# Gated delta rule inside a transformer layer: diagonal blocks of 32 tokens solved on VectorE, two levels of products after them

## The diff under test

The blocks solved row by row have 32 tokens in place of 16 (`BASE` 5 in place of 4). There are 32 blocks in each direction, so the solver works on 64 partitions in place of 128, in 31 steps of two instructions in place of 15. Its rows are dealt to slots 6 to 12 in place of 6 to 9. Sending, fetching and spreading of the solved blocks come three slots later (slots 13, 14 and 16). The level of block size 16 is gone; the levels of 32 and 64 stay in slots 17 to 22. The blocks, the system and the solved blocks lie in three buffers of the level stage in place of one, with the waits that go with it; the first mask of a level on GpSimd goes from slots 3 and 4 to 15 and 16.

```diff
 LEVELS = 7
 
-BASE = 4
+BASE = 5
 EDGE = 2 ** BASE
+NBK = P // EDGE
...
@@ -110,7 +111,7 @@
     put("bit", np.concatenate([(part >> s) & 1 for s in range(LEVELS)], 1))
     put("nobit", np.concatenate([1 - ((part >> s) & 1) for s in range(LEVELS)], 1))
     put("mlow", (part < free[:, :64]) & ((part >> 4) == (free[:, :64] >> 4)))
-    put("own16", (part >> 4) == np.arange(P // 16)[None, :])
+    put("own", (part >> BASE) == np.arange(NBK)[None, :])
     put("last", np.repeat(part == P - 1, P, 1))
     put("first", np.repeat(part == 0, P, 1))
...
@@ -839,13 +840,17 @@
         et = sb("inverse_T_side", [P, TT, P])
         ml = sb("M_level_T", [P, TT, P])
 
-        flat_d = d_[:, :, :].rearrange("p a t -> p (a t)")
-        EE = EDGE * EDGE
-        blocks, system, solved = flat_d[:, 0:EE], flat_d[:, EE:2 * EE], flat_d[:, 2 * EE:3 * EE]
-        update, own = flat_d[:, 3 * EE:3 * EE + 64], flat_d[:, 3 * EE + 64:3 * EE + 64 + TT * EDGE]
+        EE, NS = EDGE * EDGE, TT * NBK
+        blocks, system, solved = (a[:, :, :].rearrange("p a t -> p (a t)") for a in (et, d_, ml))
+        update = sb("update", [P, TT * EDGE])
+        own = update
+
+        UP = 2 * (LEVELS - BASE)
+        FT = UP + 2
+        START = 14 + 3 * (BASE - 4)
         square = lambda a: a.rearrange("p (j i) -> p j i", i=EDGE)
         scratch = io["y"].rearrange("n d -> (n d)")
-        blocks_dram, solved_dram = scratch[0:64 * EE], scratch[64 * EE:192 * EE]
+        blocks_dram, solved_dram = scratch[0:NS * EE], scratch[NS * EE:3 * NS * EE]
         SOLVE = 2 * EDGE + 3
         u_ = sb("inverse_T_beta", [P, 2, 2, P])
         at = sb("A_T_side", [P, 2, 2, P])
...
@@ -908,7 +913,7 @@
         tok = lambda t: slice(META + P * t, META + P * (t + 1))
         real = lambda t: slice(P * t, P * (t + 1))
         batch = lambda b: slice(NI * b, NI * (b + 1))
-        level_of = lambda t: ((t - 14) // 3 + BASE, (t - 14) % 3) if 14 <= t < 14 + 3 * (LEVELS - BASE) else (0, 0)
+        level_of = lambda t: ((t - START) // 3 + BASE, (t - START) % 3) if START <= t < START + 3 * (LEVELS - BASE) else (0, 0)
 
...
             def send_blocks(h):
                 sp.wait_ge(l_d, 2 * h + 2)
-                dst = blocks_dram.rearrange("(t b j i) -> b j t i", b=TT, j=EDGE, i=EDGE)
-                for b in range(TT):
+                dst = blocks_dram.rearrange("(t b j i) -> b j t i", b=NBK, j=EDGE, i=EDGE)
+                for b in range(NBK):
                     at = slice(EDGE * b, EDGE * b + EDGE)
                     sp.dma_start(dst[b, :, :, :], lt[at, :, at]).then_inc(blocks_out, 16)
 
             def fetch_blocks(h):
-                sp.wait_ge(blocks_out, 16 * TT * (h + 1))
+                sp.wait_ge(blocks_out, 16 * NBK * (h + 1))
                 if h:
-                    sp.wait_ge(xs, 6 * h)
+                    sp.wait_ge(pr, UP * h)
                 for d in range(2):
-                    sp.dma_start(blocks[64 * d:64 * d + 64, :], blocks_dram.rearrange("(p n) -> p n", n=EE)).then_inc(blocks_in, 16)
+                    sp.dma_start(blocks[NS * d:NS * d + NS, :], blocks_dram.rearrange("(p n) -> p n", n=EE)).then_inc(blocks_in, 16)
 
             def send_solved(h):
                 sp.wait_ge(solve, SOLVE * h + 2 * EDGE + 2)
                 dst = solved_dram.rearrange("(d p n) -> d p n", d=2, n=EE)
-                sp.dma_start(dst[0, :, :], solved[0:64, :]).then_inc(solved_out, 16)
-                sp.dma_start(dst[1, :, :], system[64:P, :]).then_inc(solved_out, 16)
+                sp.dma_start(dst[0, :, :], solved[0:NS, :]).then_inc(solved_out, 16)
+                sp.dma_start(dst[1, :, :], system[NS:2 * NS, :]).then_inc(solved_out, 16)
 
             def fetch_solved(h):
                 sp.wait_ge(solved_out, 32 * (h + 1))
-                back = solved_dram.rearrange("(e b i c) -> b i e c", b=TT, i=EDGE, c=EDGE)
-                for b in range(TT):
-                    sp.dma_start(blocks[EDGE * b:EDGE * b + EDGE, :].rearrange("p (e c) -> p e c", c=EDGE), back[b, :, :, :])\
+                back = solved_dram.rearrange("(e b i c) -> b i e c", b=NBK, i=EDGE, c=EDGE)
+                for b in range(NBK):
+                    sp.dma_start(blocks[EDGE * b:EDGE * b + EDGE, 0:2 * TT * EDGE].rearrange("p (e c) -> p e c", c=EDGE), back[b, :, :, :])\
                         .then_inc(solved_in, 16)
 
             order = list(loads)
...
@@ -996,9 +1001,9 @@
                         send_blocks(i - 1)
                     if b and t == 4:
                         fetch_blocks(i - 1)
-                    if b and t == 10:
+                    if b and t == 13:
                         send_solved(i - 1)
-                    if b and t == 11:
+                    if b and t == 14:
                         fetch_solved(i - 1)
                     if f and t == 4:
                         h = i - 3
...
@@ -1107,26 +1112,26 @@
                 ins.then_inc(turned, 1)
 
             def level_x(h, k, bt):
-                pe.wait_ge(ml_d, 6 * h + 2 * (k - BASE) + bt + 1)
-                pe.wait_ge(d_d, 6 * h + 2 * (k - BASE) + bt + 1)
+                pe.wait_ge(ml_d, UP * h + 2 * (k - BASE) + bt + 1)
+                pe.wait_ge(d_d, UP * h + 2 * (k - BASE) + bt + 1)
                 if k == BASE:
                     pe.wait_ge(kt_in, 2 * h + bt + 1)
                     pe.wait_ge(k_log, 3 * min(h + 2, GH))
                 else:
-                    pe.wait_ge(x_cp, 6 * h + 2 * (k - 1 - BASE) + bt + 1)
-                    pe.wait_ge(ft_up, 8 * h + 2 * (k - BASE) + bt + 1)
+                    pe.wait_ge(x_cp, UP * h + 2 * (k - 1 - BASE) + bt + 1)
+                    pe.wait_ge(ft_up, FT * h + 2 * (k - BASE) + bt + 1)
                 for j in range(NI):
                     ins = pe.matmul(quad(BX[bt])[:, j, :], ml[:, NI * bt + j, :], d_[:, NI * bt + j, :], start=True, stop=True,
                                     skip_group_check=True)
                 ins.then_inc(xs, 1)
 
             def level_p(h, k, bt):
-                pe.wait_ge(x_cp, 6 * h + 2 * (k - BASE) + bt + 1)
-                pe.wait_ge(et_d, 6 * h + 2 * (k - BASE) + bt + 1)
+                pe.wait_ge(x_cp, UP * h + 2 * (k - BASE) + bt + 1)
+                pe.wait_ge(et_d, UP * h + 2 * (k - BASE) + bt + 1)
                 if k == BASE:
                     pe.wait_ge(vt_in, 2 * h + bt + 1)
                 else:
-                    pe.wait_ge(f_up, 6 * h + 2 * (k - BASE) + bt + 1)
+                    pe.wait_ge(f_up, UP * h + 2 * (k - BASE) + bt + 1)
                 for j in range(NI):
                     n = NI * bt + j
                     if k < LAST:
...
@@ -1492,11 +1497,13 @@
                 step = lambda n: v.wait_ge(solve, SOLVE * h + n)
                 v.wait_ge(blocks_in, 32 * (h + 1))
                 beta = keep["beta_block"][:, h, :]
-                every = lambda a: a.unsqueeze(1).to_broadcast([64, EDGE, EDGE])
-
-                v.tensor_tensor(square(system[0:64, :]), square(blocks[0:64, :]), every(beta[0:64, :]), ALU.mult).then_inc(solve, 1)
-                v.tensor_tensor(square(system[64:P, :]), square(blocks[64:P, ::-1]), every(beta[64:P, ::-1]), ALU.mult).then_inc(solve, 1)
+                every = lambda a: a.unsqueeze(1).to_broadcast([NS, EDGE, EDGE])
+
+                v.tensor_tensor(square(system[0:NS, :]), square(blocks[0:NS, :]), every(beta[0:NS, :]), ALU.mult).then_inc(solve, 1)
+                v.tensor_tensor(square(system[NS:2 * NS, :]), square(blocks[NS:2 * NS, ::-1]), every(beta[NS:2 * NS, ::-1]), ALU.mult).then_inc(solve, 1)
                 step(2)
+
+            ROWS_AT = (0, 5, 10, 14, 18, 22, 26, EDGE - 1)
 
 
             def solve_rows(h, lo, hi):
@@ -1505,31 +1512,31 @@
                     step = lambda m: v.wait_ge(solve, SOLVE * h + m)
                     if j == 0:
                         v.wait_ge(unit, 2 * h + 2)
-                    part = update[:, 0:n * (j + 1)].rearrange("p (i c) -> p i c", c=j + 1)
+                    part = update[0:2 * NS, 0:n * (j + 1)].rearrange("p (i c) -> p i c", c=j + 1)
                     step(2 + 2 * j)
-                    v.tensor_tensor(part, square(system)[:, j, j + 1:EDGE].unsqueeze(2).to_broadcast([P, n, j + 1]),
-                                    square(solved)[:, j, 0:j + 1].unsqueeze(1).to_broadcast([P, n, j + 1]), ALU.mult).then_inc(solve, 1)
+                    v.tensor_tensor(part, square(system)[0:2 * NS, j, j + 1:EDGE].unsqueeze(2).to_broadcast([2 * NS, n, j + 1]),
+                                    square(solved)[0:2 * NS, j, 0:j + 1].unsqueeze(1).to_broadcast([2 * NS, n, j + 1]), ALU.mult).then_inc(solve, 1)
                     step(3 + 2 * j)
-                    below = square(solved)[:, j + 1:EDGE, 0:j + 1]
+                    below = square(solved)[0:2 * NS, j + 1:EDGE, 0:j + 1]
                     v.tensor_tensor(below, below, part, ALU.subtract).then_inc(solve, 1)
 
             def turn_back(h):
                 v.wait_ge(solve, SOLVE * h + 2 * EDGE)
 
```

(76 more changed lines are left out.)

## The program it belongs to

```python
m = jnp.where(strict, jnp.einsum('bhnid,bhnjd->bhnij', kb, k) * decay, 0.0)
rhs = jnp.concatenate([v * beta[..., None], kb * jnp.exp(gc)[..., None]], axis=-1)
sol = lax.linalg.triangular_solve(jnp.eye(C, dtype=q.dtype) + m, rhs, left_side=True,
                                  lower=True, unit_diagonal=True)
u, w = sol[..., :dv], sol[..., dv:]
...
def step(S, inp):
    u_c, w_c, a_c, qd_c, kd_c, gl_c = inp
    v_new = u_c - jnp.einsum('bhcd,bhde->bhce', w_c, S)
    o_c = jnp.einsum('bhcd,bhde->bhce', qd_c, S) + jnp.einsum('bhij,bhje->bhie', a_c, v_new)
    S = S * gl_c[..., None, None] + jnp.einsum('bhcd,bhce->bhde', kd_c, v_new)
    return S, o_c
```

## The kernel as it stood

| | before |
|---|---|
| median of 3 runs | 2400.31 us |
| profiled execution, its own time | 2400.91 us |
| its span in the trace | 2399.1 us |
| mean granted TensorE clock | 0.959 of full speed |
| PE busy | 2189.5 us (91%) |
| DVE busy | 1030.0 us (43%) |
| ACT busy | 641.9 us (27%) |
| POOL busy | 588.6 us (25%) |

### Its profile

One profiled execution on the slowest core, in us unless ns is written; L12 is line 12 of the kernel. 1 busy time (PEld: TensorE's weight loads), 2 busy tenths in 40 slices (PEclk: granted clock), 3 DMA queues, 4 the chain that ended last, 5 costly groups with the idle time before them and its releaser, 6 DMA issues. The chain is left out here.

```text
span 2399.1 us, 24475 instructions
## 1 busy us (share of the span) xinstructions
PE 2189.5 (91%) x8320; PEld 1312.9 (55%) x8320; DVE 1030.0 (43%) x2285; ACT 641.9 (27%) x1569; POOL 588.6 (25%) x721
## 2 busy tenths in 40 slices
PE   5999998779999898989968689999999979999987
PEld 3566665557666666666656434444444544444433
DVE  5444453566766767576764301021122423111116
ACT  3333342233444444444433300000000011111110
POOL 7212400022424343333334200030113112321110
PEclk9999998989999999999988889999999989999999
DMA  7302101111020202121110082220224258988835
GB/s 252 83 9 53 36 27 41 46 29 52 27 63 25 63 26 62 39 60 58 32 33 16 18 300 75 79 79 31 79 90 159 110 193 329 333 321 312 319 125 214
DMA packets 131089, 258.15 MB, mean 108 GB/s; under 512 B 71009, under 2 KB 92833, under 8 KB 117393
## 3 DMA queue, kind: packets, MB, share of 16 engines
q1 hardware_dynamic: 114432, 236.53, 28.8%
q0 software_dynamic: 16528, 20.00, 2.6%
HBM read 236.89 MB, written 38.44 MB: 115 GB/s over the span
## 5 line engine op out<-in xcount | busy, mean ns | idle before, releaser
L1036 PE MATMUL gdn_bank<-hT,w_head 128*128 128x347 f32 (+2 forms) x1408 | 487.6, 492 | 11.5 <-ACT gdn_raw L1228 5.0
L1036 PEld LDWEIGHTS gdn_bank<-hT,w_head 128*128 128x128 f32 x1408 | 262.0, 194 | 167.5 <-issue 62.6
L2393 PE MATMUL tail_bank<-tail_arena 128*128 128x512 f32 x544 | 243.8, 602 | 2.2 <-DVE tail_arena L2121 1.2
L2235 PE MATMUL tail_bank<-hT,tail_arena 128*128 128x512 f32 x512 | 225.2, 598 | 15.0 <-DMA tail_arena<-in_w_merge 15.0
L446 PE MATMUL front_bank<-hT,front_arena 128*128 128x347 f32 (+5 forms) x512 | 179.9, 497 | 0.0
L2235 PEld LDWEIGHTS tail_bank<-hT,tail_arena 128*128 128x128 f32 x512 | 98.0, 192 | 137.6 <-issue 121.5
L2393 PEld LDWEIGHTS tail_bank<-tail_arena 128*128 128x128 f32 x544 | 102.4, 193 | 120.0 <-issue 120.0
L1687 POOL TENSOR_TENSOR gdn_q_decayed<-gdn_k_q,gdn_decay_tiles 128x128 f32<-128x128 f32 x128 | 76.6, 619 | 293.4 <-ACT gdn_decay_tiles L1341 257.4
L1970 DVE SCALAR_TENSOR_TENSOR tail_arena<-tail_arena,tail_bank 128x512 f32<-128x512 f32 x32 | 20.6, 684 | 284.4 <-PE tail_bank L2253 275.9
L304 POOL DMA_DIRECT2D front_arena<-in_bias x192 | 102.0, 541 | 147.3 <-DVE front_arena L686 145.3
L446 PEld LDWEIGHTS front_bank<-hT,front_arena 128*128 128x128 f32 x512 | 95.2, 194 | 57.3 <-issue 26.9
(11 more groups left out here) (356 smaller groups left out, 3501.8 us busy)
## 6 DMA issues: line engine op xcount, KB each, us to landing
tail_arena<-in_w_gate_up SPq DMA_DIRECT2D x34, 2048.0 KB, 8.7
tail_arena<-in_w_down SPq DMA_DIRECT2D x34, 1024.0 KB, 11.9
w_head<-in_w_gdn SPq DMA_DIRECT2D x32, 512.0 KB, 4.2
tail_arena<-in_w_merge SPq DMA_DIRECT2D x16, 1024.0 KB, 5.1
tail_arena<-in_w_merge SPq DMA_DIRECT2D x16, 768.0 KB, 4.4
gdn_decay_rows<-s_rows SPq DMA_DIRECT2D x8, 1024.0 KB, 7.6
gdn_decay_tiles<-s_rows SPq DMA_DIRECT2D x128, 64.0 KB, 3.5
tail_arena<-s_y SPq DMA_DIRECT2D x8, 1024.0 KB, 11.9
```

What stands on the lines that cost most here:

```text
L1036: ins = pe.matmul(abank(n)[:, 0:hi - lo], w[:, ld % 2, c, :], hT[:, c, lo:hi], start=(c == 0), stop=(c == DC - 1))
L2235: ins = pe.matmul(bank[q][:, :], w_gate[:, DC * q + c, :], hT[:, c, META + HALF * k:META + HALF * k + HALF], start=(c == 0), stop=(c == DC ...
L2393: ins = pe.matmul(bank[2 + b % 2][:, :], xT[:, b % 2, c, :], w_up[b % RING][:, c, :], start=(c == 0), stop=(c == DC - 1))
```

## Forecast, written ahead of the run

VectorE was taken to bound slots 6 to 12, TensorE the later ones: 14 us growth less 4 to 5 back, net +9.5 us a head, +76 over eight, slightly more without projections: 2480 us, range 2446 to 2512.

## On the chip

The kernel now needs 2.0% more time.

The changed kernel took 2446.27 us (median of 4 runs, 2444.25 to 2453.45) against 2401.07 us for the kernel before (four executions here, in place of the three above): a ratio of 1.020, 95% interval 1.017 to 1.023, some 45 us slower.

A forecast was written before the change was run, and what follows sets the result against it.

The forecast's parts named there:

- the mechanism of the loss: Slots 6 to 12: VectorE, already the bound there, gets some 18 us more per head; TensorE waits behind solver rows.
- the growth: Slots 6 to 12: some 18 us more VectorE work a head, 4 us absorbed by idle time, so 14 us longer.
- what comes back: Later slots, bounded by TensorE: one level less gives back 4 to 5 us a head.
- The 4 us added for the round without projections: Rounds without projections: slightly more loss than the +76 us over eight heads, giving 2480 us.
- The price of the solver: Solver instructions on VectorE: 7.4 us a head before, 23.9 after, at 0.20 us plus 1.05 ns an element.
- the DMA round trip: Slots 13 to 15: they hold the DMA round trip, so it is off the path.
- The rival: Whole round: VectorE's extra work fills idle time, TensorE's shorter queue saves 8 x 4 us, 2368 us; faster 0.05.

## Review

### Why the prediction was right, and where its sum was not

A round of the delta rule has 24 slots, three for each chunk of the head that is being scanned; a full round has projections, a solver and a scan in it. Spreading means laying the solved blocks out over the 128x128 matrices, with a transpose and masks, on VectorE.

The main cause of the 45 us is VectorE's added work in slots in which it already was the bound. With 18.1 us a head of VectorE work added to the kernel before in slots 6 to 12, dealt to the slots as the longer solver deals it and with nothing else changed, the time went from 2401.1 to 2490.6 us. In the changed kernel TensorE's wait for the scan's state behind solver rows went from 2.32 to 6.62 us in a full round. About half of the 90 us comes back, and most of that from the spreading's later place, not from the missing level.

The prediction, slower and about 2480 us with a range of 2446 to 2512, had the mechanism of the loss. That the time, 2446.27, lies inside the range is luck: two of the four executions (2444.25 and 2445.72) were below its lower end, and the loss was 45 us where 80 were forecast. Two terms of the sum were off, both to the same side: the growth by 2.8 us a head, 22 us in all, and what comes back by 1 us a head, 8 us in all. The 4 us added for the round without projections were no error: it grew by 8.5 us, a full round by 4.9 on average.

- **The price of the solver was right.** The prediction put 23.9 us a head against 7.4, from the slope between instructions of 15 and 64 elements. The changed kernel's 62 solver instructions a head take 21.6 us (86.8 + 86.2 us over 8 heads) and about 2.0 us of gaps, 23.6 together. An instruction of 31 elements takes 0.18 us, one of 255 elements 0.42, so most of a short one is a fixed part. The Trainium skill, "VectorE: DVE Perf Modes", section "The TRN2 errata", gives an fp32 `tensor_tensor` of N elements (N + 151)/0.96 ns; by that 255 elements take an estimated 423 ns, and the trace agrees with 0.42 us. By the same formula some 0.16 us of each instruction, an estimate, do not depend on its elements.
- **The growth of slots 6 to 12 was put too high.** It was forecast at 14 us a head. With the added work alone the kernel grew by 89.6/8 = 11.2 us a head, and the full rounds also by 11.2 us on average (112.6 to 123.8). So idle time took in 18.1 - 11.2 = 6.9 us, where the prediction put down 4.
- **What the change gives back was put down to the wrong thing.** The prediction gave 4 to 5 us a head to the missing level, since TensorE was to be the bound of the later slots. With the level left out and solver, transfers and spreading in their old slots, the kernel took 2386.2 us, 14.8 under the kernel before: 1.9 us a head. With the added work in place the missing level was worth 9 us (2490.6 to 2481.7), 1.1 a head. In slots 12 to 14 VectorE was the bound, and the 2.2 us of the level's first product turned into a 2.27 us wait for VectorE. In slots 15 to 17 VectorE waits at the end for a chain through TensorE's sums and ScalarE's normalisation (3.80 us, with six passes put back in place of the level's). These six cost nothing: the kernel took 2386.6 us with them and 2386.2 without.
- **The term that was missed is the move of the spreading from slot 13 to slot 16.** It holds VectorE for 5 us ahead of slot 14's state. Moved with its transfers, in the kernel without the level, it was worth 33 us (2386.2 to 2353.1), over 4 us a head; with the added work in place, where the solver rows differ too, 35 us (2481.7 to 2446.3). In this layout the later slots are free only because one level less is run, so the move belongs to the change. The prediction used the new slots only to say that the DMA round trip fits. In total 89.6 - 45.2 = 44.4 us came back, 5.5 us a head, near the 4 to 5 forecast, but by another mechanism; that the sizes were close is luck too.
- **The rival fell.** That VectorE's work would fill idle time all over the round, at 2368 us, is refuted by the time. Each slot holds a phase of the scan that needs both engines, and slots 0 to 5 and 18 to 23 took 25.8 and 26.7 us in a full round with the solver short or long, so their idle time was out of reach of work in slots 6 to 12.
- **TensorE's clock looks like a minor part, but its share stays open.** In the changed kernel it was granted at 0.50 of full speed (1.2 GHz) after the 6.62 us wait and at 1.00 (2.4 GHz) two slots on, and eight matmul records that took 2.50 us took 4.83. The Trainium skill, "TensorE: Matmul & The Clock Gate", Part 1, says that an idle array's clock is at 1.2 GHz and a busy one's at 2.4 GHz; the trace agrees, with 0.50 and 1.00. VectorE was busy 5.46 of the 5.70 us of that slow stretch, so most of it is hidden. The kernel before has slow stretches of its own: its slots 9 to 11 took 11.6 us at a granted 1.00 and 14.6 at 0.77. In the changed kernel they took 14.4 to 14.6 us in every full round, with VectorE full. A visible part lies in the last head's scan, where no solver runs in either kernel (windows view, kernel before and changed kernel; time, busy time of PE, PEld, DVE, ACT and POOL with their instructions, granted clock, DMA share, GB/s):

```profile
1310.00:1363.40 53.40, 39.63 (x169) 29.88 (x170) 17.65 (x52) 15.73 (x42) 12.69 (x25) 0.78 0.07 21
```

```profile
1351.40:1409.20 57.80, 45.18 (x169) 34.08 (x170) 17.99 (x51) 15.72 (x42) 12.68 (x25) 0.65 0.06 19
```

With the same 169 matmul records this stretch took 4.4 us more at a granted 0.65 than at 0.78, about a tenth of the loss. That these 4.4 us belong to the change is not shown: one profiled execution of each of the eight kernels is on record, and the stretch took 53.3 us at 0.78 with the added work in place and the level left out, and 57.7 at 0.65 in a kernel with neither the longer solver nor that work. What the slow clock adds in the full rounds stays open too: filling TensorE's waits in slots 8 and 14 with matmuls nobody reads raised the round's clock from 0.94 to 0.96 and made the kernel 10 us slower, since slow stretches came up in slots where TensorE's time counts.

### What to carry to other kernels

Where two engines meet in every slot, add up each engine's work slot by slot: work moved into a slot costs what goes beyond the idle time there (11.2 of 18.1 us here), and work removed from a slot that another engine bounds gives nothing. When a change takes a stage out, ask what the freed slots let move: here moving 5 us of VectorE work three slots later was worth more than the stage itself (33 us against 15). A row-by-row solver grows about with the cube of its edge in elements and with the edge in instructions: doubling the edge made 1360 elements 10912 and 30 instructions 62, and the time a head went from 7.5 to 23.6 us. Before a single round stands for all of them, compare it with the others: here the round shown put the growth at 5.9 us, and the average of six was 4.9.

### What was not expected of the hardware

Giving TensorE matmuls to do in its waits did not hold its clock. With 5.34 us of them in the wait that had been 6.6 us the granted clock stayed at 1.00 through that wait and the slot behind it, but it fell to 0.50 (834.5 to 838.7 us) behind the next waits, of 2.75 and 1.07 us, and the kernel took 2456.5 us in place of 2446.3. And the clock of a stretch with the same instructions differs between profiled executions: the kernel without the level and the one with VectorE passes put back had full rounds of the same length, but their last head's scan took 53.3 us at a granted 0.78 and 57.7 us at 0.65. That need not come from the program. The medians of the two are the same (2386.2 and 2386.6 us), and the profiled execution of the second took 2389.2 us at a mean granted 0.949 where its three others took 2385.8 to 2387.3 at 0.954 to 0.956.
